# The first head's picks gathered in two halves, and its scores searched in PSUM

## The chip, the cores and the metric

The kernel runs on all 8 cores of one Trainium2 chip. Each core computes 64 of the 512 tokens, with no exchange between cores. The metric is the device time in microseconds (us) of the slowest core.

## The reference

One layer of a decoder: a token mixer (an RWKV-7 branch and a latent-attention branch, merged by gates), and behind it a product-key expert layer (PEER). The change lies in the expert layer, which is this, cut to what matters:

```python
def peer_ffn(hn, peer_w_query, peer_sub_keys, peer_u, peer_v):   # T = 512 tokens, D = 1024
    q = (xt @ peer_w_query).reshape(T, PEER_HEADS, 2, D_QUERY // 2)            # 8 heads
    sc = jnp.einsum("thpd,hpnd->thpn", q, peer_sub_keys)                       # 2 x 128 keys
    s_top, i_top = lax.top_k(sc, PEER_TOPK)                                    # 16 of 128, twice
    cand_s = (s_top[:, :, 0, :, None] + s_top[:, :, 1, None, :]).reshape(T, PEER_HEADS, 256)
    cand_i = (i_top[:, :, 0, :, None] * N_KEYS + i_top[:, :, 1, None, :]).reshape(T, PEER_HEADS, 256)
    best_s, best_pos = lax.top_k(cand_s, PEER_TOPK)                            # 16 of 256
    expert_idx = jnp.take_along_axis(cand_i, best_pos, axis=-1)                # row numbers, < 16384
    gates = jax.nn.softmax(best_s, axis=-1)
    ...
        u = peer_u[idx]
        act = jax.nn.gelu(jnp.einsum("td,ted->te", x_blk, u), approximate=False)
        return jnp.einsum("te,ted->td", g * act, peer_v[idx])
```

The layer's output is h + peer_ffn(RMSNorm(h)). Each token picks 8 x 16 = 128 experts, and each pick needs one row of `peer_u` and one of `peer_v`, 4 KB each.

## The kernel before

The program is written engine by engine, with semaphores set by hand; each engine executes its own list in the order written. There are two phases: `phase_trunk` (the mixer, up to h) and `phase_peer` (the expert layer), with a barrier between them. Nothing in the first is changed.

In `phase_peer` the 64 tokens of a core fill 128 partitions twice over: partitions 0 to 63 hold the tokens with the first four heads, 64 to 127 the same tokens with the last four. So four rounds l = 0 to 3 (`HL`), called heads here, do all eight. For each head:

- TensorE: `queries` (L1574), a transposition `turn_queries` (L1584), and `scores` (L1593), which writes 2 x 128 scores per partition to PSUM bank 3 or 4 by turns.
- ScalarE copies the scores from PSUM to the SBUF tile `sc` (L1659).
- VectorE waits for that copy and searches. `best_of` (L1691 to L1695) takes the eight largest (`max`), their places (`max_index`), strikes them out (`match_replace`), and takes the next eight and their places. It does this for both lists of 128, forms the 16 x 16 sums `cand` (L1708), and does it again on these 256. What comes out is `best_i`, 16 positions. L1714 to L1722 turn these into row numbers `index`: high and low four bits of a position, a comparison with 0 to 15, a product with the key numbers and a sum, once for each of the two lists (L1718 to L1720), and the product-sum of both (L1721). `link` makes each of these wait for the one before it. The last raises `picks_ready`.
- GpSimd (POOL) waits for `picks_ready` and issues one indirect DMA for each pick j (L1768): 128 rows of 8 KB (u and v side by side in `peer_uv`), 1 MB, into one of 19 slots (`rows`). There are 64 picks. The first ten slots are free from the start; pick 10 waits for the last head's queries (`q_done`), pick 18 for the last scores (`sc_done`), since those slots hold their weights, and from pick 19 on each waits until the slot's old row is used (`row_used`). The last two picks are fetched in halves (L1774).
- After all four heads VectorE goes through the picks: a dot product of 1024 elements (L1748), and the weight from ScalarE's gelu and the gate (L1741). TensorE multiplies the row's v by it and sums in PSUM (L1628), and raises `row_used`.

The order of the work around the change is thus set by three hand-written lists: VectorE's (search of head 0, 1, 2, 3, then dots), POOL's (picks 0 to 63), and the queue of 16 DMA engines that the picks share.

Of the kernel before, what the change touches and what calls it, by code (L numbers as in the profile page):

```python
# [20 lines left out]
ALU = mybir.AluOpType  # L21
ACT = mybir.ActivationFunctionType
AX = mybir.AxisListType
# [1497 lines left out]
def phase_peer(nc, k, io):  # L1521
# [22 lines left out]
    iota = k.const("iota").unsqueeze(1).to_broadcast([P, TOPK, TOPK])  # L1544
    with nc.Block() as block:
# [16 lines left out]
        def _(pe):  # L1562
# [24 lines left out]
            def scores(l):  # L1587
                pe.wait_ge(qT_out, l + 1)
                if l >= 2:
                    pe.wait_ge(sc_out, l - 1)  # L1590
# [43 lines left out]
        def _(act):  # L1634
# [13 lines left out]
            for l in range(HL):  # L1648
# [9 lines left out]
                act.wait_ge(sc_done, l + 1)  # L1658
                act.activation(sc[:, l].rearrange("p s n -> p (s n)"), ps[:, 3 + l % 2, 0:2 * NK], ACT.Copy).then_inc(sc_out, 1)  # L1659
                if l == 0:  # L1660
                    act.wait_ge(rep_done, 1)
                    act.activation(xrep.rearrange("p (b n) -> p b n", b=2), ps[:, 5:7], ACT.Copy).then_inc(rep_out, 1)
# [11 lines left out]
        def _(dve):  # L1674
# [14 lines left out]
            def best_of(lists):  # L1689

                for stage in (lambda s, v, i, r: dve.max(v[:, 0:8], s),  # L1691
# [3 lines left out]
                              lambda s, v, i, r: dve.max_index(i[:, 8:16], v[:, 8:16], r)):  # L1695
# [6 lines left out]

            for l in range(HL):
                own = slice(l * TOPK, (l + 1) * TOPK)
                dve.wait_ge(sc_out, l + 1)
                best_of([(sc[:, l, s], top[:, s], top_i[:, s], rest[:, s]) for s in range(2)])
# [4 lines left out]
                best_of([(cand, best, best_i, cand_rest)])  # L1711
                dve.tensor_scalar(gates[:, own], best, best[:, 0:1], None, ALU.subtract).then_inc(gate_in, 1)

                link(dve.tensor_scalar(pos[:, 0], best_i, 4, None, ALU.logical_shift_right))  # L1714
                link(dve.tensor_scalar(pos[:, 1], best_i, 15, None, ALU.bitwise_and))
                link(dve.tensor_copy(posf[:, :, :], pos[:, :, :]))
                for s in range(2):
                    link(dve.tensor_tensor(hit[:, s], posf[:, s].unsqueeze(2).to_broadcast([P, TOPK, TOPK]), iota, ALU.is_equal))  # L1718
                    link(dve.tensor_tensor(hit[:, s], hit[:, s], keyf[:, s].unsqueeze(1).to_broadcast([P, TOPK, TOPK]), ALU.mult))  # L1719
                    link(dve.tensor_reduce(picked[:, s], hit[:, s], AX.X, ALU.add))  # L1720
                link(dve.scalar_tensor_tensor(index_f[:, own], picked[:, 0], float(NK), picked[:, 1], ALU.mult, ALU.add))  # L1721
# [199 lines left out]
```

## Time and profile before

| | |
|---|---|
| time, median of 3 runs | 516.41 us (515.52 to 518.52) |
| the profiled execution's own time | 516.24 us |
| its span, first to last instruction, slowest core (core 0) | 514.4 us |
| spans of cores 0 to 7 | 514.4, 506.6, 513.1, 510.0, 513.7, 506.1, 513.6, 506.1 us |
| busy in the span: TensorE, VectorE, ScalarE, POOL | 74%, 60%, 29%, 24% |
| packets of the gathers (software DMA queue) | 67.11 MB, 38.2% of 16 engines' span |
| HBM read | 110.24 MB, 215 GB/s over the span |

Times within a span count from the core's first instruction. Core 0 is in the expert phase from about 282 us on, searches from 294 to 334 us, and works through the picks from 335 to 511 us. A timeline row gives start, duration, engine, line, operation, what is written and read, and in brackets the idle time before it with what ended it. "arena" is the one SBUF array that holds all tiles, "ps" is PSUM.

### The profile page before, as it was taken

What the parts mean: (1) busy time and instruction counts of PE and PEld (TensorE: products, weight loads), DVE (VectorE), ACT (ScalarE), POOL (GpSimd) and SP (SyncE); (2) the same over time, 40 slices, a digit from 0 to 9 for tenths busy, and PEclk for the clock granted to TensorE, in tenths of its full rate; (3) what the DMA queues carried; (4) which work ended last, traced back from release to release, by engine and by line L of the source; (5) the groups of instructions that cost most, each with busy time, mean ns of one, the idle gap of its engine ahead of it and who ended that gap; (6) DMA issues with size and microseconds to landing.
All of it is one profiled execution on the core that took longest, in us unless ns stands there. A gap on an engine that the chain in (4) does not pass through costs nothing. (4 is left out here: it accounts for less than half of the span.)

```text
span 514.4 us, 9191 instructions; the slowest of 8 cores (506.1 to 514.4 us)
## 1 busy us (share of the span) xinstructions
PE 379.3 (74%) x3744; PEld 173.3 (34%) x3744; DVE 307.3 (60%) x671; ACT 147.3 (29%) x319; POOL 124.6 (24%) x125
## 2 busy tenths in 40 slices
PE   1998979888799587889986885066666566666656
PEld 0555434478457366545532432011111011111111
DVE  2588859947824478466542399996454444454444
ACT  3268792434446444212120213111000000000000
POOL 3860000000592000000000027348444334340000
PEclk9998989998999855599999889569555555555566
DMA  8725233150415522422699419999999999999994
GB/s 237 233 61 187 82 124 114 51 184 5 129 50 196 177 84 84 164 92 75 238 310 326 191 26 311 326 345 343 343 341 348 318 330 347 340 348 344 338 321 176
DMA packets 20346, 111.10 MB, mean 216 GB/s; under 512 B 2480, under 2 KB 2864, under 8 KB 10064
## 3 DMA queue, kind: packets, MB, share of 16 engines
q0 software_dynamic: 9504, 67.11, 38.2%
q1 hardware_dynamic: 10384, 43.17, 25.0%
q8 instruction: 30, 0.49, 0.4%
q10 hardware_dynamic: 416, 0.23, 0.2%
q14 instruction: 12, 0.10, 0.1%
HBM read 110.24 MB, written 0.26 MB: 215 GB/s over the span
## 5 line engine op out<-in xcount | busy, mean ns | idle before, releaser
L1628 PE MATMUL ps<-arena 128*64 128x512 f32 x256 | 112.4, 979 | 81.4 <-DVE arena L1741 81.4
L1748 DVE CUSTOM_DVE_ANT_0 arena<-arena 128x1024 f32<-128x1024 f32 x64 | 78.4, 1225 | 79.7 <-DMA arena<-in_peer_uv_dram,arena 79.5
L1768 POOL DMA_INDIRECT arena<-in_peer_uv_dram,arena x62 | 71.3, 1150 | 223.4 <-DVE arena L1722 146.7
L1628 PEld LDWEIGHTS ps<-arena 128*64 128x64 f32 x256 | 20.7, 193 | 173.1 <-issue 173.1
L1667 ACT ACTIVATE arena<-arena 128x1 f32<-128x1 f32 x64 | 13.0, 203 | 162.1 <-DVE arena L1748 162.1
L451 PE MATMUL ps<-arena 128*128 128x65 f16 (+2 forms) x408 | 52.3, 289 | 5.4 <-DVE arena L1152 5.4
L1514 POOL TENSOR_TENSOR arena<-arena,consts 128x512 f32<-128x512 f32 x20 | 25.7, 1316 | 94.2 <-PE ps L495 76.1
L451 PEld LDWEIGHTS ps<-arena 128*128 128x128 f16 (+1 forms) x408 | 26.7, 101 | 33.9 <-issue 10.4
L587 PE MATMUL ps<-arena 64*64 64x64 f32 x1152 | 29.4, 267 | 11.2 <-issue 4.9
L587 PEld LDWEIGHTS ps<-arena 64*64 64x64 f32 x1152 | 26.1, 176 | 23.6 <-issue 14.7
L467 PE MATMUL ps<-arena 128*128 128x512 f32 x48 | 23.4, 645 | 10.5 <-DVE arena L1161 10.5
L1378 DVE TENSOR_TENSOR arena<-ps,arena 128x512 f32<-128x512 f32 x16 | 11.1, 692 | 28.3 <-PE ps L587 28.2
L1152 DVE SCALAR_TENSOR_TENSOR arena<-arena 128x1024 f16<-128x1024 f32 (+1 forms) x18 | 20.4, 1132 | 8.6 <-ACT arena L918 8.6
L1092 ACT ACTIVATE arena<-ps 128x512 f32<-128x512 f32 x20 | 11.9, 596 | 37.5 <-PE ps L587 33.1
L1741 DVE TENSOR_SCALAR arena<-consts,arena 128x64 f32<-128x64 f32 x64 | 19.8, 310 | 0.0
L918 ACT ACTIVATE arena<-arena 128x1024 f16<-128x1024 f32 (+1 forms) x18 | 17.5, 978 | 3.8 <-DMA arena<-in_w_in_dram 3.8
L1574 PE MATMUL ps<-arena 128*64 128x512 f32 x64 | 17.8, 707 | 0.0
L1027 ACT ACTIVATE arena<-arena 64x256 f32<-64x256 f32 x40 | 16.6, 415 | 3.9 <-DVE arena L1314 3.2
L467 PEld LDWEIGHTS ps<-arena 128*128 128x128 f32 x48 | 9.7, 207 | 21.9 <-DVE arena L1161 11.0
L785 PE MATMUL ps<-arena 128*64 128x512 f32 x64 | 16.8, 613 | 0.0
L567 PE MATMUL ps<-arena 64*64 64x64 f32 x256 | 13.0, 268 | 2.4 <-DVE arena L1425 2.3
L567 PEld LDWEIGHTS ps<-arena 64*64 64x64 f32 x256 | 11.7, 178 | 8.0 <-issue 8.0
(310 smaller groups left out, 538.4 us busy)
## 6 DMA issues: line engine op xcount, KB each, us to landing
arena<-in_w_in_dram SPq DMA_DIRECT2D x19, 512.0 KB, 4.2
arena<-in_w_gate_dram SPq DMA_DIRECT2D x8, 1024.0 KB, 8.2
arena<-in_w_q_dram SPq DMA_DIRECT2D x8, 1024.0 KB, 17.7
arena<-in_w_out_dram SPq DMA_DIRECT2D x8, 512.0 KB, 5.7
arena<-in_xT_dram SPq DMA_DIRECT2D x8, 256.0 KB, 7.1
arena<-in_mla_w_o_dram SPq DMA_DIRECT2D x4, 512.0 KB, 7.0
arena<-in_rw_w_o_dram SPq DMA_DIRECT2D x4, 512.0 KB, 4.0
arena<-in_peer_uv_dram,arena POOLq DMA_INDIRECT x66, 46.8
```

Source lines behind the costliest of these rows:

```text
L451: last = pe.matmul(ps[0:m, bank_of(name), 0:cols.stop - cols.start], w[:, part_of(name), f, 0:m], xs[:, f, cols], start=f == 0 and w is w_ ...
L467: last = pe.matmul(ps[:, bank_of(TILES[n])], ring[n % NRAW][:, f], xw[:, f], start=f == 0, stop=f == KT - 1)
L567: last = pe.matmul(ps[HALF[e], bank_, q * C:(q + 1) * C], stationary[HALF[e], s_at + q], moving[HALF[e], m_at + q], start=True, stop=True)
L587: last = pe.matmul(ps[out, bank_ + b, i * C:(i + 1) * C], stationary[rows, s_at + q], moving[rows, m_at + q], start=True, stop=True)
L918: act.activation(w_hi[:, part_of(name), :, 0:tile_m(name)], tile_raw(name), ACT.Copy, scale=SCALE).then_inc(w_hi_ready, 1)
L1152: dve.scalar_tensor_tensor(w_lo[:, part_of(name), :, 0:m], tile_raw(name), SCALE, w_hi[:, part_of(name), :, 0:m], ALU.mult, ALU.subtract). ...
L1514: pool.tensor_tensor(group(dst, g), group(AabT, g), level_mask(f"level{level}_t", slice(0, P), GP), ALU.mult).then_inc(level_ready, 1)
L1574: last = pe.matmul(ps[HALF[b], 1 + l % 2], hwT[:, i, HALF[b]], k.w_q[l][b][:, i], start=i == 0, stop=i == 3)
L1628: last = pe.matmul(ps[HALF[b], 5 + b], weights[:, j % 4], rows[s][:, D + b * T:D + (b + 1) * T], start=False, stop=j == PICKS - 1)
L1741: dve.tensor_scalar(weights[:, j % 4], fold, acts[:, j:j + 1], gates[:, j:j + 1], ALU.mult, ALU.mult).then_inc(weight_ready, 1)
L1748: dve.tensor_tensor_reduce(junk, rows[s][:, 0:D], xrep, 1.0, 0.0, ALU.mult, ALU.add, dots[:, j:j + 1]).then_inc(dot_done, 1)
L1768: pool.indirect_dma_start(rows[s], None, io["peer_uv"], bass.IndirectOffsetOnAxis(ap=index[:, j:j + 1], axis=0)).then_inc(row_ld[s], 16)
```

## The change

Three things change. The scores of head 0 are no longer copied to SBUF: VectorE waits for `sc_done` and searches bank 3 of PSUM itself, and TensorE, before it writes head 2's scores to that bank, waits for `picks_ready` 1 instead of the copy. The search of head 0's 256 sums is cut in two: after the first eight, their positions are turned into row numbers at once and `picks_ready` is raised, and the second eight are searched after that and raise it again; POOL waits at pick 0, at pick 8, and at picks 16, 32 and 48. And the code that makes row numbers (now `rows_of`) does both lists in one instruction each, for all heads.

```diff
--- before.py
+++ after.py
@@ -1541,7 +1541,7 @@
     NROWS = len(rows)
     ps = k.ps
     fold = k.const("fold_twice")[:, 0:C]
-    iota = k.const("iota").unsqueeze(1).to_broadcast([P, TOPK, TOPK])
+    iota = k.const("iota").unsqueeze(1).unsqueeze(1)
     with nc.Block() as block:
         sq_done, hw_ready, hT_done, hT_out, ss_done, rt_ready, rstd_ready, hn_ready = map(
             k.sem, ("sq_done", "hw_ready", "hT_done", "hT_out0", "ss_done", "rt_ready", "rstd_ready", "hn_ready"))
@@ -1586,8 +1586,10 @@
 
             def scores(l):
                 pe.wait_ge(qT_out, l + 1)
-                if l >= 2:
-                    pe.wait_ge(sc_out, l - 1)
+                if l == 2:
+                    pe.wait_ge(picks_ready, 1)
+                if l == 3:
+                    pe.wait_ge(sc_out, 1)
                 for i in range(4):
                     half, side = divmod(i, 2)
                     last = pe.matmul(ps[HALF[half], 3 + l % 2, side * NK:(side + 1) * NK], qT[:, l % 2, i], k.subk[:, 4 * l + i], start=True, stop=True)
@@ -1655,9 +1657,10 @@
                     if l >= 2:
                         act.wait_ge(sc_done, l - 1)
                     act.activation(qT[:, l % 2].rearrange("p i t -> p (i t)"), ps[:, 7, 0:4 * C], ACT.Copy).then_inc(qT_out, 1)
-                act.wait_ge(sc_done, l + 1)
-                act.activation(sc[:, l].rearrange("p s n -> p (s n)"), ps[:, 3 + l % 2, 0:2 * NK], ACT.Copy).then_inc(sc_out, 1)
-                if l == 0:
+                if l:
+                    act.wait_ge(sc_done, l + 1)
+                    act.activation(sc[:, l].rearrange("p s n -> p (s n)"), ps[:, 3 + l % 2, 0:2 * NK], ACT.Copy).then_inc(sc_out, 1)
+                else:
                     act.wait_ge(rep_done, 1)
                     act.activation(xrep.rearrange("p (b n) -> p b n", b=2), ps[:, 5:7], ACT.Copy).then_inc(rep_out, 1)
             for l in range(HL):
@@ -1686,13 +1689,13 @@
             dve.wait_ge(qT_done, 1)
             dve.tensor_copy(qT[:, 0].rearrange("p i t -> p (i t)"), ps[:, 7, 0:4 * C]).then_inc(qT_out, 1)
 
-            def best_of(lists):
+            def best_of(lists, part_=slice(0, 5)):
 
                 for stage in (lambda s, v, i, r: dve.max(v[:, 0:8], s),
                               lambda s, v, i, r: dve.max_index(i[:, 0:8], v[:, 0:8], s),
                               lambda s, v, i, r: dve.match_replace(r, v[:, 0:8], s, -3.0e38),
                               lambda s, v, i, r: dve.max(v[:, 8:16], r),
-                              lambda s, v, i, r: dve.max_index(i[:, 8:16], v[:, 8:16], r)):
+                              lambda s, v, i, r: dve.max_index(i[:, 8:16], v[:, 8:16], r))[part_]:
                     for one in lists[:-1]:
                         link_later(stage(*one))
                     link(stage(*lists[-1]))
@@ -1700,26 +1703,43 @@
             def link_later(ins):
                 return ins
 
+            def rows_of(l, first, n):
+
+                at_, own = slice(first, first + n), slice(l * TOPK + first, l * TOPK + first + n)
+                grid = [P, 2, n, TOPK]
+                link(dve.tensor_scalar(pos[:, 0, at_], best_i[:, at_], 4, None, ALU.logical_shift_right))
+                link(dve.tensor_scalar(pos[:, 1, at_], best_i[:, at_], 15, None, ALU.bitwise_and))
+                link(dve.tensor_copy(posf[:, :, at_], pos[:, :, at_]))
+                link(dve.tensor_tensor(hit[:, :, at_], posf[:, :, at_].unsqueeze(3).to_broadcast(grid), iota.to_broadcast(grid), ALU.is_equal))
+                link(dve.tensor_tensor(hit[:, :, at_], hit[:, :, at_], keyf.unsqueeze(2).to_broadcast(grid), ALU.mult))
+                link(dve.tensor_reduce(picked[:, :, at_], hit[:, :, at_], AX.X, ALU.add))
+                link(dve.scalar_tensor_tensor(index_f[:, own], picked[:, 0, at_], float(NK), picked[:, 1, at_], ALU.mult, ALU.add))
+                dve.tensor_copy(index[:, own], index_f[:, own]).then_inc(picks_ready, 1)
+
             for l in range(HL):
                 own = slice(l * TOPK, (l + 1) * TOPK)
-                dve.wait_ge(sc_out, l + 1)
-                best_of([(sc[:, l, s], top[:, s], top_i[:, s], rest[:, s]) for s in range(2)])
+                if l:
+                    dve.wait_ge(sc_out, l)
+                    lists = [sc[:, l, s] for s in range(2)]
+                else:
+                    dve.wait_ge(sc_done, 1)
+                    lists = [ps[:, 3, s * NK:(s + 1) * NK] for s in range(2)]
+                best_of([(lists[s], top[:, s], top_i[:, s], rest[:, s]) for s in range(2)])
                 link(dve.tensor_copy(keyf[:, :, :], top_i[:, :, :]))
                 link(dve.tensor_tensor(cand.rearrange("p (a b) -> p a b", a=TOPK),
                                        top[:, 0].unsqueeze(2).to_broadcast([P, TOPK, TOPK]),
                                        top[:, 1].unsqueeze(1).to_broadcast([P, TOPK, TOPK]), ALU.add))
-                best_of([(cand, best, best_i, cand_rest)])
-                dve.tensor_scalar(gates[:, own], best, best[:, 0:1], None, ALU.subtract).then_inc(gate_in, 1)
-
-                link(dve.tensor_scalar(pos[:, 0], best_i, 4, None, ALU.logical_shift_right))
-                link(dve.tensor_scalar(pos[:, 1], best_i, 15, None, ALU.bitwise_and))
-                link(dve.tensor_copy(posf[:, :, :], pos[:, :, :]))
-                for s in range(2):
-                    link(dve.tensor_tensor(hit[:, s], posf[:, s].unsqueeze(2).to_broadcast([P, TOPK, TOPK]), iota, ALU.is_equal))
-                    link(dve.tensor_tensor(hit[:, s], hit[:, s], keyf[:, s].unsqueeze(1).to_broadcast([P, TOPK, TOPK]), ALU.mult))
-                    link(dve.tensor_reduce(picked[:, s], hit[:, s], AX.X, ALU.add))
-                link(dve.scalar_tensor_tensor(index_f[:, own], picked[:, 0], float(NK), picked[:, 1], ALU.mult, ALU.add))
-                dve.tensor_copy(index[:, own], index_f[:, own]).then_inc(picks_ready, 1)
+                if l:
+                    best_of([(cand, best, best_i, cand_rest)])
+                    dve.tensor_scalar(gates[:, own], best, best[:, 0:1], None, ALU.subtract).then_inc(gate_in, 1)
+                    rows_of(l, 0, TOPK)
+                else:
+
+                    best_of([(cand, best, best_i, cand_rest)], slice(0, 2))
+                    rows_of(l, 0, TOPK // 2)
+                    best_of([(cand, best, best_i, cand_rest)], slice(2, 5))
+                    dve.tensor_scalar(gates[:, own], best, best[:, 0:1], None, ALU.subtract).then_inc(gate_in, 1)
+                    rows_of(l, TOPK // 2, TOPK // 2)
             for side in range(2):
                 link(dve.tensor_scalar(split_f[:, side], index_f[:, WHOLE:], 2.0, float(side), ALU.mult, ALU.add))
             dve.tensor_copy(split_index[:, :, :], split_f[:, :, :]).then_inc(split_ready, 1)
@@ -1755,8 +1775,12 @@
         @block.gpsimd
         def _(pool):
             for j in range(PICKS):
-                if j % TOPK == 0:
-                    pool.wait_ge(picks_ready, j // TOPK + 1)
+                if j == 0:
+                    pool.wait_ge(picks_ready, 1)
+                if j == TOPK // 2:
+                    pool.wait_ge(picks_ready, 2)
+                if j and j % TOPK == 0:
+                    pool.wait_ge(picks_ready, j // TOPK + 2)
                 s, _ = row_slot(j)
                 if j == len(early):
                     pool.wait_ge(q_done, HL)
```

VectorE around the first `picks_ready`, before. This is head 0, from the places of the first eight among the 256 sums to the last instruction of the row numbers:

```order
L1692 MAX_INDEX arena<-arena 128x8
L1693 MATCH_REPLACE arena<-arena 128x256
L1694 MAX arena<-arena 128x8
L1695 MAX_INDEX arena<-arena 128x8
L1712 TENSOR_SCALAR arena<-arena 128x16
L1714 TENSOR_SCALAR arena<-arena 128x16
L1715 TENSOR_SCALAR arena<-arena 128x16
L1716 CAST arena<-arena 128x32
L1718 TENSOR_TENSOR arena<-arena,consts 128x256
L1719 TENSOR_TENSOR arena<-arena 128x256
L1720 TENSOR_REDUCE arena<-arena 128x16
```

L1718 to L1720 then come once more, and L1721 and L1722 end the head. The same place in the changed kernel; L1717 is the first that raises `picks_ready`:

```order
L1695 MAX_INDEX arena<-arena 128x8
L1710 TENSOR_SCALAR arena<-arena 128x8
L1711 TENSOR_SCALAR arena<-arena 128x8
L1712 CAST arena<-arena 128x2x8
L1713 TENSOR_TENSOR arena<-arena,consts 128x2x128
L1714 TENSOR_TENSOR arena<-arena 128x2x128
L1715 TENSOR_REDUCE arena<-arena 128x2x8
L1716 SCALAR_TENSOR_TENSOR arena<-arena 128x8
L1717 CAST arena<-arena 128x8
L1696 MATCH_REPLACE arena<-arena 128x256
L1697 MAX arena<-arena 128x8
L1698 MAX_INDEX arena<-arena 128x8
```

The second search of the sums (three instructions, and the gate's subtraction behind it) has moved from ahead of the row numbers to behind the first eight of them, and eight instructions stand between, where thirteen stood after it; a second set of eight follows.

POOL from its first pick on, before. The semaphores have the names that their numbers had in the first phase: `trunk_vec_ld` is `picks_ready`, `trunk_gate_ld2` is `q_done`, `trunk_gate_ld6` is `sc_done`:

```order
L1768 DMA arena<-in_peer_uv_dram,arena 128x2048 [waits trunk_vec_ld]
L1768 DMA arena<-in_peer_uv_dram,arena 128x2048 x9
L1768 DMA arena<-in_peer_uv_dram,arena 128x2048 [waits trunk_gate_ld2]
L1768 DMA arena<-in_peer_uv_dram,arena 128x2048 x5
L1768 DMA arena<-in_peer_uv_dram,arena 128x2048 [waits trunk_vec_ld]
```

And in the changed kernel:

```order
L1792 DMA arena<-in_peer_uv_dram,arena 128x2048 [waits trunk_vec_ld]
L1792 DMA arena<-in_peer_uv_dram,arena 128x2048 x7
L1792 DMA arena<-in_peer_uv_dram,arena 128x2048 [waits trunk_vec_ld]
L1792 DMA arena<-in_peer_uv_dram,arena 128x2048
L1792 DMA arena<-in_peer_uv_dram,arena 128x2048 [waits trunk_gate_ld2]
L1792 DMA arena<-in_peer_uv_dram,arena 128x2048 x5
```

One wait is added, at pick 8; no DMA is added, removed or put in another place.

## Rows read from the trace of the kernel before

**Rows 1.** The page, 40 equal slices of 12.9 us: busy tenths of the DMA engines

```profile
DMA  8725233150415522422699419999999999999994
```

**Rows 2.** Windows, core 0: stretch, us, busy us of each engine, PEclk, DMA share, GB/s

```profile
293.60:303.75 10.15, 8.90 (x47) 4.00 (x45) 9.33 (x39) 2.51 (x5) 0.00 (x0) 0.89 0.00 0
303.75:313.80 10.05, 8.02 (x43) 3.12 (x39) 9.28 (x40) 2.14 (x4) 7.62 (x8) 0.94 0.66 209
313.80:335.00 21.20, 2.58 (x20) 1.55 (x20) 19.58 (x85) 4.46 (x12) 10.43 (x12) 0.70 0.99 313
360.00:400.00 40.00, 25.40 (x52) 4.21 (x52) 19.34 (x40) 2.64 (x13) 16.60 (x14) 0.50 0.99 343
```

**Rows 3.** The chain of waits, core 0: start, us, what (x merged)

```profile
338.11 3.70 PE ps L1628 x8
...
357.16 48.74 DMA arena<-in_peer_uv_dram,arena
```

**Rows 4.** Gathers (L1768) and dots (L1748), by core: core 0 dots; core 1; core 4

```profile
L1748 DVE CUSTOM_DVE_ANT_0 arena<-arena x64: 1223/1225/1227, 335.1 to 505.5; 128x1024 f32<-128x1024 f32 x64
...
L1768 POOL DMA_INDIRECT arena<-in_peer_uv_dram,arena x62: 933/1045/1614, 299.2 to 443.9; - x62
L1748 DVE CUSTOM_DVE_ANT_0 arena<-arena x64: 1224/1226/1227, 330.3 to 498.3; 128x1024 f32<-128x1024 f32 x64
...
L1768 POOL DMA_INDIRECT arena<-in_peer_uv_dram,arena x62: 932/1072/1982, 305.0 to 451.4; - x62
L1748 DVE CUSTOM_DVE_ANT_0 arena<-arena x64: 1224/1225/1227, 342.5 to 506.4; 128x1024 f32<-128x1024 f32 x64
```

**Rows 5.** Timeline of POOL, core 0

```profile
304.05 1.19 POOL L1768 DMA_INDIRECT arena<-in_peer_uv_dram,arena  x1 [146.43 <-DVE arena L1722]
305.54 0.94 POOL L1768 DMA_INDIRECT arena<-in_peer_uv_dram,arena  x1 [0.30 <-issue]
...
340.36 0.94 POOL L1768 DMA_INDIRECT arena<-in_peer_uv_dram,arena  x1 [12.78 <-PE ps L1628]
```

**Rows 6.** Timeline of ScalarE and VectorE, core 0, head 0

```profile
293.25 0.38 ACT L1659 ACTIVATE arena<-ps 128x256 f32<-128x256 f32 x1 [7.42 <-PE ps L1593]
293.66 0.49 DVE L1691 MAX8 arena<-arena 128x8 f32<-128x128 f32 x2 [1.26 <-ACT arena L1659]
...
298.34 0.09 DVE L1693 MATCH_VALUE_LOAD arena<-arena 128x8 f32 x1
...
300.00 0.17 DVE L1714 TENSOR_SCALAR arena<-arena 128x16 uint32<-128x16 uint32 x1
...
300.62 0.42 DVE L1718 TENSOR_TENSOR arena<-arena,consts 128x256 f32<-128x256 f32 x1
...
302.00 0.43 DVE L1718 TENSOR_TENSOR arena<-arena,consts 128x256 f32<-128x256 f32 x1
...
303.37 0.17 DVE L1721 SCALAR_TENSOR_TENSOR arena<-arena 128x16 f32<-128x16 f32 x1
303.58 0.17 DVE L1722 CAST arena<-arena 128x16 uint32<-128x16 f32 x1
```

**Rows 7.** Timeline of VectorE, core 0: sources in PSUM and in SBUF

```profile
270.63 0.42 DVE L1466 TENSOR_TENSOR arena<-ps,arena 128x256 f32<-128x256 f32 x1 [3.91 <-PE ps L869]
271.09 0.42 DVE L1467 TENSOR_TENSOR arena<-arena 128x256 f32<-128x256 f32 x1
...
280.32 0.69 DVE L1472 TENSOR_TENSOR arena<-ps,arena 128x512 f32<-128x512 f32 x1 [7.43 <-PE ps L902]
...
290.03 0.75 DVE L1685 TENSOR_SCALAR arena<-ps,small 128x512 f32<-128x512 f32 x1 [4.95 <-PE ps L1574]
```

**Rows 8.** Timelines: TensorE of core 0; ScalarE of core 5; ScalarE of core 4

```profile
309.36 3.61 PE L1574 MATMUL ps<-arena 128*64 128x512 f32 x16
...
314.20 0.69 ACT L1653 ACTIVATE arena<-ps,small 128x512 f32<-128x512 f32 x1 [10.46 <-DMA arena<-in_w_gate_dram]
...
330.44 0.38 ACT L1659 ACTIVATE arena<-ps 128x256 f32<-128x256 f32 x1 [11.55 <-DMA arena<-in_w_gate_dram]
```

## The prediction

> **What bounds the kernel now.** I read the page's slices first, then windows over the expert phase, then the chain, then the other cores. In the slices the DMA engines are at 9 tenths or more from slice 25 to slice 39, the last 195 us but the very end [rows 1]. The windows show the edge: nothing moves from 293.60 to 303.75 us while VectorE is busy 9.33 of 10.15 us; in the next 10.05 us the share is 0.66, so the engines are full from about 303.75 + 0.34 x 10.05 = 307.2 us on; then 0.99 [rows 2]. The reader should see an idle queue, a search, and then a full queue to the end. In the full stretch TensorE is busy 25.40 of 40 us and VectorE 19.34 [rows 2]: neither bounds it. A pick is 128 x 8 KB = 1.049 MB, at 343 GB/s [rows 2] one every 3.06 us, and 64 of them take 196 us: 307.2 + 196 = 503, where the last dots stand (505.5) [rows 4]. So the time is the start of the gathers, plus a fixed amount of transfer, plus a tail.
>
> The chain tells it otherwise: it runs through the whole search, the first dots and TensorE's first products (338.11), then a reissue of slots, then a DMA of 48.74 us [rows 3]. A DMA of 48.74 us is one that stood behind 48.74 / 3.06 = 16 picks. The chain follows an issue into a queue that was full anyway, so it doesn't show what a later issue would cost. The other cores do. Core 1 issues its first gather at 299.2 and starts its last dot at 498.3: 199.1 us. Core 4: 305.0 to 506.4, 201.4 us. Core 0: 304.05 to 505.5, 201.4 us. And core 4's first dot comes at 342.5, 37.5 us after its first gather, where core 0 has 335.1 - 304.05 = 31.1; those 6.4 us aren't seen at its end [rows 4, 5]. The end goes with the first gather, not with the end of the search.
>
> **The copy that goes.** ScalarE starts the copy at 293.25, the first MAX8 at 293.66 [rows 6]. Without it VectorE starts where ScalarE did: 0.41 us gained, all on the path, since the queue is idle. ScalarE goes on to its next wait earlier, which gives nothing: it waits for TensorE there.
>
> **Six reads move to PSUM** (two `max`, two `max_index`, two `match_replace`; the later two `max` read the SBUF tile `rest`). The trace has no search in PSUM. The nearest rows: a sum of 256 elements with one source in PSUM takes 0.42, with both in SBUF 0.42; of 512 elements with PSUM, 0.69 and, in another operation, 0.75 [rows 7]. I take 0, the like-for-like pair. Bounds: 6 x (0.75 - 0.69) = 0.36 us more, and as much less, since a cheaper PSUM read isn't excluded either. The Trainium skill (VectorE: DVE Perf Modes, the TRN2 errata) has a fixed part of 58 cycles for a VectorE instruction from SBUF and 120 from PSUM, at 0.96 GHz. By that the six would cost an estimated 6 x 62 / 0.96 = 0.39 us more and the whole gain would be 3.05 us; the pair of 0.42 us in this trace doesn't show that difference.
>
> **The first eight.** Before, from the start of the second search (298.34) to the end of L1722 (303.58 + 0.17 = 303.75) are 5.41 us [rows 6]. Now the eight row-number instructions stand there. Their steps, start to start: three small ones 300.00 to 300.62, 0.62; one set of three on 256 elements 300.62 to 302.00, 1.38 (2 lists x 8 picks x 16 = 256 again, so one set does both lists); the last two from 303.37 to 303.75, 0.38. Sum 2.38 us [rows 6]. Gain 5.41 - 2.38 = 3.03. Two uncertainties: small ones on 8 instead of 16 columns can only be as fast or a little faster (0 to 0.05 us each, 5 of them); the three big ones have patterns of one dimension more and a source repeated within them, which no row shows in this form; between 0 and the price of a 512-element row, 3 x (0.69 - 0.42) = 0.81 us more. I take 0, since repeated sources already run at 0.42 in L1718.
>
> **Start of the gathers.** 0.41 + 3.03 = 3.44 us: `picks_ready` at 300.31 instead of 303.75, first gather at 300.61 instead of 304.05 [rows 5], engines full from about 303.8 instead of 307.2.
>
> **The wait at pick 8.** Behind it in POOL's list stand all other gathers. The second eight are ready after the second search and gate (298.34 to 300.00, 1.66) and another 2.38: 4.04 us after the first. POOL needs 7 x 1.24 + 1.5 = 10.2 us to issue the first eight [rows 5], so it doesn't wait; if it did, eight picks give the queue 24.5 us.
>
> **The rest of the search.** Head 0 ends 2 x 2.38 - (303.75 - 300.00) - 0.41 = 0.60 us later than before. In each of heads 1 to 3 two sets of three (0.46 each) become one set on 512 elements, 0.69 + 0.04 = 0.73: 3 x (0.92 - 0.73) = 0.57 us less [rows 6, 7]. The first dot comes 1.1 us earlier (334.0). This hides behind the queue: 19 slots hold 58 us of transfer, so the reissue must come by about 303.8 + 58 = 362; it came at 340.36 [rows 5] and would come at 339.2. On core 4 the cover is less by 6.4 us, still over 15.
>
> **TensorE's new wait.** Head 2's scores wait for `picks_ready` 1, at 300.3. They come just before the last queries, which start at 309.36 [rows 8]: nothing is held. Those end at 313.0, and pick 10 needs them; it would now be issued at 300.61 + 0.25 + 10 x 1.24 = 313.3, so still no wait, with ten picks in the queue as cover.
>
> **The sum.** All of it but 3.44 us is off the path. The profiled execution took 516.24 us (span 514.4 and 1.8 around it): 516.24 - 3.44 = 512.8. The median of the runs is 0.17 above: 513.0 us, a gain of 0.67%.
>
> **Rivals.**
> (a) The chain is right and the end of the search sets the end, through dots and slots. Then the gain is the 1.1 us of the first dot: 515.3. For it: the chain [rows 3]. Against it: core 4's 6.4 us [rows 4], and 20 us of cover. The same time comes out, roughly, if the price of the new forms is at its dear end: 3.44 - 0.36 - 0.81 = 2.3 us, 514.1.
> (b) The early start is paid back by the queue. From 313.80 to 335.00 it moves 313 GB/s and later 343 [rows 2]. If it is VectorE's search that slows it, 3.44 us more lie beside it, at 9%: 0.3 us. If it is POOL's dense issue of 19 gathers, nothing changes, since there are as many. 513.3 at most; it decides nothing by itself.
> (c) Slower: holds. On core 5 ScalarE's L1653 starts 10.46 us late, on core 4 L1659 11.55 us late, each put down to a weight load that had long landed [rows 8]; both fall after the queue is full. So something that engines need, I suppose their instructions, comes slowly beside the gathers. With the change more of heads 1 to 3 on TensorE and ScalarE lies beside a full queue. The place is pick 10, which needs the last queries. Ten picks last from 303.8 to 334.4 and an issue takes 3.2 us to fill the engines, so the queries may come by 331.2, 18.2 us late. Two holds in a row (22.0 us) would make the queue run dry for 3.8 us: 516.41 - 3.44 + 3.8 = 516.8, even. From there each further hold counts: with half of a third, 5 us, 521.8. Against it: no core shows more than one such hold before its last queries. The Trainium skill (Runtime: NRT & Kernel Launch, Instruction fetch mechanics) says that the sequencer fetches the next page while it executes the current one and that the cost of a page boundary is mostly hidden. By that rule (c) has no place and the sum stays at 3.44; the holds of about 11 us here don't fit with it, if they are fetches.
> (d) The first gathers are held by the DVE search that now runs beside them, until head 0 is through (304.4): first gather at 304.65, 0.6 us later than before: 517.0. Against it: POOL issues beside the search of head 1 in 0.94 us each without a gap [rows 5].
>
> **Numbers.** The forecast 0.76; (a) with the dear forms 0.13; (d) 0.05, (c) 0.06 ((b) lies within the forecast). The forecast's own range is 512.0 to 514.2: the bounds of the forms (+0.36 + 0.81, -0.36 - 0.25) with a little for the median of a few runs, which spread over 3 us before. What a measurement of this kernel can tell from no change is about 0.5%, 2.6 us; the forecast lies only 0.8 beyond it. Faster by more: nine tenths of the forecast, 0.68, and a little of (a), 0.70. Within 0.5%: the rest of both, (d) and half of (c): 0.25. Slower: 0.05. The range to hold 8 in 10: 511.5 to 515.8.
>
> **What would show it.** First gather of core 0 near 300.6 and 7.4 us after the first MAX8's new start, which itself stands 0.03 us behind the scores; last dot near 502.1; the same distance of 199 to 202 us between both on every core; the DMA engines idle no longer than 300.6; MAX8, FIND_INDEX8 and MATCH_REPLACE8 on PSUM within 0.06 us of 0.49 for two, 0.28 and 0.28; the 128x2x128 forms 0.42; no gap in POOL's issues at pick 8. Wrong if the distance from first gather to last dot grows by 3 us, or if the distance stays and the first gather is not early.

## The result, and the profile after

| | before | after |
|---|---|---|
| time, median, first timing (7 and 7 runs) | 516.95 us | 514.31 us, ratio 0.995 (0.993 to 0.9971) |
| time, median, second timing (18 and 7 runs) | 517.52 us | 513.88 us, ratio 0.9931 (0.9905 to 0.9957) |
| profiled execution's own time, span | 516.24, 514.4 us | 515.59, 513.8 us |
| spans of cores 0 to 7 in it | above | 500.4, 509.3, 510.9, 508.6, 513.8, 507.7, 511.8, 505.6 us |
| slowest core in it | 0 | 4 |

Some executions are slower, with a lower granted clock on the cores of one die (one of 529.52 us after the change, with 0.71 to 0.75 on cores 4 to 7); the ratios and the mean spans below leave them out. Both timings together, weighted by their intervals, give 0.9943, give or take 0.0016: 2.9 us less (2.1 to 3.8). 3.44 us were forecast. The two profiled executions differ by 0.65 us only, and the slowest core is another, so the spans say little; the stretches have to be read one by one.

The page of the changed kernel, busy tenths of the DMA engines in 40 slices of the span: the queue fills in the same slice as before [rows 1] and stays full to the same slice.

```profile
DMA  8825232250324622422689719999999999999994
```

The timeline of core 4, the slowest now: TensorE's scores of head 0, VectorE's search up to the first eight row numbers, POOL's first gathers.

```profile
295.43 0.66 PE L1595 MATMUL ps<-arena 128*64 128x128 f32 x8 [0.61 <-DVE arena L1690]
...
296.13 0.50 DVE L1694 MAX8 arena<-ps 128x8 f32<-128x128 f32 x2 [0.85 <-PE ps L1595]
296.66 0.09 DVE L1695 MATCH_VALUE_LOAD arena<-arena,ps 128x8 f32 x1
296.74 0.29 DVE L1695 FIND_INDEX8 arena<-arena,ps 128x8 uint32<-128x128 f32 x1
...
297.67 0.28 DVE L1696 MATCH_REPLACE8 arena<-arena,ps 128x128 f32<-128x128 f32 x1
...
299.16 0.18 DVE L1728 CAST arena<-arena 128x32 f32<-128x32 uint32 x1
...
300.83 0.17 DVE L1710 TENSOR_SCALAR arena<-arena 128x8 uint32<-128x8 uint32 x1
...
301.45 0.42 DVE L1713 TENSOR_TENSOR arena<-arena,consts 128x256 f32<-128x256 f32 x1
...
303.03 0.17 DVE L1717 CAST arena<-arena 128x8 uint32<-128x8 f32 x1
...
303.49 1.19 POOL L1792 DMA_INDIRECT arena<-in_peer_uv_dram,arena  x1 [145.06 <-DVE arena L1717]
...
312.43 0.93 POOL L1792 DMA_INDIRECT arena<-in_peer_uv_dram,arena  x1 [0.31 <-issue]
313.66 0.94 POOL L1792 DMA_INDIRECT arena<-in_peer_uv_dram,arena  x1 [0.30 <-issue]
```

The scores start at 295.43 and the first gather at 303.49: 8.06 us. Before, the scores started at 292.55 on core 0 and the first gather at 304.05 [rows 5]: 11.50.

```profile
292.55 0.66 PE L1593 MATMUL ps<-arena 128*64 128x128 f32 x8 [0.61 <-DVE arena L1687]
```

All eight cores show 11.50 or 11.51 before and 8.06 to 8.08 after. MAX8 starts 0.04 us behind the scores' end; from its start to the CAST of L1728 are 3.03 us, from PSUM, where they were 3.01 from SBUF. The last row of core 4's timeline is pick 8 (its first gather is pick 0), behind the new wait, after the usual 0.30 us.

Gathers (L1792) and dots (L1768), first and last start, cores 0 and 4:

```profile
L1792 POOL DMA_INDIRECT arena<-in_peer_uv_dram,arena x62: 933/1074/1982, 294.6 to 437.0; - x62
L1768 DVE CUSTOM_DVE_ANT_0 arena<-arena x64: 1224/1225/1227, 328.0 to 492.9; 128x1024 f32<-128x1024 f32 x64
...
L1792 POOL DMA_INDIRECT arena<-in_peer_uv_dram,arena x62: 932/1070/1980, 303.5 to 450.6; - x62
L1768 DVE CUSTOM_DVE_ANT_0 arena<-arena x64: 1224/1226/1227, 337.0 to 504.7; 128x1024 f32<-128x1024 f32 x64
```

First gather to last dot: 198.3 and 201.2 us here; over the eight cores 198.3 to 202.2, mean 200.66, where before they were 199.1 to 202.0, mean 200.57 [rows 4, 5]. Nothing that the gathers gained at the front was given back behind. What did move is the stage ahead of the change: on the slowest core the scores began 295.43 - 292.55 = 2.9 us later than on the slowest core before, in code that is the same. 2.88 later, 3.44 shorter, 0.04 less from the first gather to the end of the span (210.35 and 210.31): 0.6 us less in the span, 514.4 to 513.8. That start lay between 287.0 and 293.5 us over the cores before and between 286.5 and 295.4 after. The time is that of the slowest of eight such draws, so two single executions can't show a gain of 3 us, and medians of seven show it with 1 us of scatter.

### The profile page after: what moved, and what is told of

Read it like the earlier page. It is cut to its first block and busy times, and to the rows that moved or that the text cites. A ratio compares the mean times of both kernels' runs of the same rounds, so it can differ in the third digit from the quotient of the medians.

```text
span 513.8 us, 9186 instructions; the slowest of 8 cores (500.4 to 513.8 us)
## 1 busy us (share of the span) xinstructions
PE 379.0 (74%) x3744; PEld 172.3 (34%) x3744; DVE 306.8 (60%) x667; ACT 146.7 (29%) x318; POOL 124.6 (24%) x125
## 5 line engine op out<-in xcount | busy, mean ns | idle before, releaser
L1792 POOL DMA_INDIRECT arena<-in_peer_uv_dram,arena x62 | 71.5, 1153 | 221.6 <-DVE arena L1717 145.1
L1768 DVE CUSTOM_DVE_ANT_0 arena<-arena 128x1024 f32<-128x1024 f32 x64 | 78.4, 1225 | 77.1 <-DMA arena<-in_peer_uv_dram,arena 76.9
## 6 DMA issues: line engine op xcount, KB each, us to landing
arena<-in_w_q_dram SPq DMA_DIRECT2D x8, 1024.0 KB, 17.4
```

The lines of the kernel that those rows point to most:

```text
L1768: dve.tensor_tensor_reduce(junk, rows[s][:, 0:D], xrep, 1.0, 0.0, ALU.mult, ALU.add, dots[:, j:j + 1]).then_inc(dot_done, 1)
L1792: pool.indirect_dma_start(rows[s], None, io["peer_uv"], bass.IndirectOffsetOnAxis(ap=index[:, j:j + 1], axis=0)).then_inc(row_ld[s], 16)
```

## The experiments

Each was timed beside the kernel before, and a cut in the code is marked by "...". Theory A is that of the prediction: the end stands some 200 us behind the first gather, whatever the search does after it. Theory B is its rival (a): the end of the search sets the end. Ratios are against the kernel before; "changed kernel" is 0.9943. "Mean span" is that of the eight cores, averaged over the executions of one timing: it scatters less than the time, which is that of the slowest core.

**The changed kernel again** (`again`).

> The changed kernel once more, timed beside the kernel before. Theory A (the end stands a fixed 199 to 202 us behind the first gather, so what the start gains the end gains): 3.4 us less than before, ratio 0.9933, with first scores to first gather 8.1 us (11.5 before) on every core. Theory B (the end of the search, which moved by 1.1 us, sets the end): ratio 0.998. If the ratio is again near 0.995 while scores to gather is 3.4 us shorter and gather to last dot unchanged, the missing 0.9 us is scatter of the stage ahead of the change, which differed by 2.9 us between the two profiled executions.

Ratio 0.9931 (0.9905 to 0.9957), median 513.88. Scores to first gather 8.07 us (mean of 8 cores), first gather to last dot 200.15. B's 0.998 is outside. The mean span is 507.35 us, where the kernel before has 511.12: 3.8 us less, give or take 0.8. Nothing of the 3.4 us is missing here.

**Head 0 whole** (`whole`): its search and row numbers as in the other heads, POOL without the wait at pick 8.

```diff
-                if l:
+                if True:
                     best_of([(cand, best, best_i, cand_rest)])
```

> The changed kernel with head 0 not split: all sixteen picks are searched, then turned into row numbers in one go, as in the other heads; PSUM source and one instruction for both lists stay. Theory A: the first gather comes later by the second search and gate, 1.66 us, and by three instructions on 512 instead of 256 elements, 3 x 0.27 = 0.81: 2.47 us. Scores to first gather 10.5 us; time 1.0 us less than before, ratio 0.998. Theory B: the search ends 1.6 us earlier than in the changed kernel (one set of row numbers less: 2.38 less 0.81), so the time would be 1.6 us lower than the changed kernel's, ratio 0.994.

Scores to first gather 10.55 us: 2.48 later than in the changed kernel, where 2.47 were worked out. Ratio 0.9967 (0.9947 to 0.9987): A's 0.998 is inside, B's 0.994 just outside. By the times of the slowest core the split alone is worth 0.0024, give or take 0.0026, which could be nothing. The mean spans show it: 509.88 us against 507.35 in `again`, which was timed beside it, 2.5 us, give or take 0.8. B had this kernel 1.6 us below the changed one.

**Head 0's scores copied again** (`copy`): the split and the one set for both lists stay.

```diff
...
-                    dve.wait_ge(sc_done, 1)
-                    lists = [ps[:, 3, s * NK:(s + 1) * NK] for s in range(2)]
+                dve.wait_ge(sc_out, l + 1)
+                lists = [sc[:, l, s] for s in range(2)]
```

> The changed kernel with head 0's scores copied to SBUF by ScalarE again, as the other heads' are, and searched there; the split and the one instruction for both lists stay. Theory A: first gather 0.41 us later, the copy, plus or minus what the six searching instructions cost more or less from PSUM: in the changed kernel's trace they take 0.50, 0.29 and 0.28 us where before they took 0.49, 0.28 and 0.28, so nothing. Scores to first gather 8.5 us, ratio to before 0.994 (0.4 us above the changed kernel, less than the timing can tell). Theory B (end of the search sets the end): the search ends 0.41 later too, ratio 0.9987. A rule of 62 cycles more for a read from PSUM would give 0.41 - 0.39 = 0.02 us: scores to first gather 8.1.

Scores to first gather 8.45 us, 0.39 more: the copy was worth 0.41 and reading from PSUM costs 0.02 in all. This is a price of this very search, from SBUF and from PSUM in otherwise equal kernels. Ratio 0.9933 (0.9909 to 0.9958), not to be told from the changed kernel.

**The lists one by one again** (`lists`).

```diff
-                ...
-                link(dve.tensor_reduce(picked[:, :, at_], hit[:, :, at_], AX.X, ALU.add))
+                for s_ in range(2):
+                    ...
+                    link(dve.tensor_reduce(picked[:, s_, at_], hit[:, s_, at_], AX.X, ALU.add))
```

> The changed kernel with the row numbers made list by list again: twice three instructions on 128 elements for head 0's eights, on 256 for the other heads. Theory A: only head 0's first eight are on the path: six of about 0.28 + 0.04 instead of three of 0.46, 0.54 us more, scores to first gather 8.6 us; ratio 0.994. Theory B: the search ends 2 x 0.54 + 1.71 = 2.8 us later than in the changed kernel, ratio 0.9985.

Scores to first gather 8.64 us, 0.57 more. Ratio 0.9945 (0.9925 to 0.9965): B's 0.9985 is outside, though the first dot came 2.6 us later after the first gather than in the changed kernel (36.8 against 34.2 us, means).

**Ten us before the first picks** (`late_first`), and **ten us behind them** (`late_second`). The same instructions, 20 in number, in two places:

```diff
                     best_of([(cand, best, best_i, cand_rest)], slice(0, 2))
+                    for _ in range(20):                                       # late_first
+                        link(dve.match_replace(cand_rest, best[:, 0:8], cand, -3.0e38))
                     rows_of(l, 0, TOPK // 2)
+                    for _ in range(20):                                       # late_second
+                        link(dve.match_replace(cand_rest, best[:, 0:8], cand, -3.0e38))
```

> The changed kernel with 20 further match_replace of the 256 sums (0.50 us each, result not used) before the first eight row numbers: the first gather, and all behind it, 10.0 us later. Theory A (the start of the gathers sets the end one for one): time 10.0 us above the changed kernel's, 6.5 above before, ratio 1.0126. Theory B (the end of the search): the same 10.0, so this run measures the slope and not the rival; a slope under one, because the gathers have room to catch up, would show as less than 10.

> The same 20 instructions, moved behind the first eight row numbers: the first gather is where the changed kernel has it, the second eight picks, the other heads and the dots all come 10.0 us later. Theory A: POOL waits a few us at pick 8 and the end doesn't move, since eight picks keep the queue busy for 24.5 us and 19 slots for 58: time as the changed kernel, ratio 0.993. Theory B: 10.0 us above the changed kernel, ratio 1.0126.

Ahead of the first picks they moved the first gather by 10.43 us (a step is 0.52, not 0.50) and the ratio to 1.011 (1.0091 to 1.0128), 8.6 us above the changed kernel. Behind them, the ratio stayed at 0.9946 (0.9928 to 0.9964), where B has 1.0126. The mean spans of the two are 517.34 and 507.72 us, 9.6 apart, give or take 1.5. This pair decides between A and B: the delay of VectorE's whole list is the same in both, only the place against the first `picks_ready` differs. POOL's timeline of core 3, the slowest of `late_second`, picks 7, 8 and 19, and two windows (columns as in rows 2):

```profile
310.06 0.94 POOL L1794 DMA_INDIRECT arena<-in_peer_uv_dram,arena  x1 [0.27 <-issue]
315.68 0.94 POOL L1794 DMA_INDIRECT arena<-in_peer_uv_dram,arena  x1 [4.68 <-DVE arena L1717]
...
350.21 0.94 POOL L1794 DMA_INDIRECT arena<-in_peer_uv_dram,arena  x1 [21.53 <-PE ps L1630]
...
310.00:315.00 5.00, 4.22 (x27) 1.66 (x23) 4.62 (x17) 1.07 (x2) 0.94 (x1) 1.00 1.01 295
330.00:335.00 5.00, 0.00 (x0) 0.00 (x0) 4.66 (x17) 0.31 (x2) 0.00 (x0) 0.50 0.97 347
```

POOL waits 4.68 us for the second eight, with the DMA share at 1.01 during the wait: the first eight picks cover it. Its next long wait ends 10 us later than it otherwise would, and the queue still doesn't run dry.

**Twenty us before the first picks** (`later_first`): the loop of `late_first` with 40 instead of 20. It was run because 8.6 of 10.4 us left open whether a fifth is caught up behind.

> The changed kernel with 40 instead of 20 further match_replace before the first eight row numbers. Twenty of them moved the first gather by 10.45 us and the time by 8.6 us, 1.3 either way. If the end follows the first gather one for one (theory A), 40 move it by 20.9 us and the time by as much: 20.9 above the changed kernel, ratio 0.9943 + 0.0404 = 1.035. If the stretch behind can catch up a fifth, as the 8.6 of 10.45 would have it: 17 us above, ratio 1.027, with first gather to last dot 4 us shorter than 200.4.

Ratio 1.036 (1.0333 to 1.0388), 0.0417 x 516.95 = 21.6 us above the changed kernel for a first gather 20.9 us later, and first gather to last dot 200.3 us. Nothing is caught up; that 8.6 was less than 10.4 was scatter.

**Thirty us before the dots** (`late_dots`): 60 such instructions behind the last head.

> 60 such instructions, 30 us, behind the last head's picks, ahead of the dots: all 64 picks are known in time, but the slots come back 30 us later. Theory A with its cover of 19 slots: first dot near 364 us on a core whose engines are full from 303.8, POOL's 20th gather near 369, the engines full again 3.2 us later, where the queue ran out at 303.8 + 58.1 = 361.9: dry for about 10 us, time 10 us above the changed kernel, ratio 1.013. If the cover were unlimited: 0.993. Theory B: 30 us above, ratio 1.051.

Ratio 1.0151 (1.0129 to 1.0172), 10.8 us above the changed kernel. Core 6, the slowest: POOL's first gather and its twentieth, then windows.

```profile
302.42 1.18 POOL L1794 DMA_INDIRECT arena<-in_peer_uv_dram,arena  x1 [142.64 <-DVE arena L1717]
...
374.32 0.94 POOL L1794 DMA_INDIRECT arena<-in_peer_uv_dram,arena  x1 [45.83 <-PE ps L1630]
...
330.00:335.00 5.00, 0.00 (x0) 0.00 (x0) 4.62 (x16) 1.55 (x3) 0.00 (x0) 0.50 0.99 349
335.00:340.00 5.00, 0.00 (x0) 0.00 (x0) 4.69 (x18) 0.04 (x1) 0.00 (x0) 0.50 1.02 347
...
360.00:365.00 5.00, 0.00 (x0) 0.00 (x0) 4.69 (x19) 0.00 (x0) 0.00 (x0) 0.50 0.94 388
365.00:370.00 5.00, 0.00 (x0) 0.00 (x0) 4.65 (x20) 0.00 (x0) 0.00 (x0) 0.50 0.03 13
370.00:375.00 5.00, 2.92 (x8) 1.00 (x10) 4.86 (x12) 0.81 (x4) 0.68 (x1) 0.50 0.00 0
375.00:380.00 5.00, 4.40 (x18) 0.85 (x15) 4.73 (x10) 0.61 (x3) 3.56 (x5) 0.99 0.83 244
380.00:390.00 10.00, 7.56 (x30) 1.59 (x28) 10.00 (x24) 1.42 (x8) 7.87 (x8) 1.00 0.99 290
```

The share falls at about 364.7 (0.94 of the window) and is back at about 375.9: 11 us dry. So the 19 slots keep the engines busy until 62.3 us after the first gather, against 58.1 + 3.2 = 61.3 in the prediction. A second thing stands in the windows at 330 to 340: VectorE at 4.6 of 5 us in search instructions, POOL at rest, and the queue at 347 to 349 GB/s. VectorE's search beside the queue doesn't slow it.

**The square, and pick 0 ahead** (`square`, `pick0`): earlier first gathers than the changed kernel's. The eight largest of the 16 x 16 sums come from the eight largest of each list, and the largest one is the sum of the two largest.

```diff
+                if l == 0:
+                    square, eight = cand_rest[:, 0:64], slice(0, 8)
+                    link(dve.tensor_copy(keyf[:, :, eight], top_i[:, :, eight]))
+                    # pick0 only: row number of the two largest, raises picks_ready for pick 0
+                    link(dve.scalar_tensor_tensor(index_f[:, 0:1], keyf[:, 0, 0:1], float(NK), keyf[:, 1, 0:1], ALU.mult, ALU.add))
+                    dve.tensor_copy(index[:, 0:1], index_f[:, 0:1]).then_inc(picks_ready, 1)
+                    ...
+                    best_of([(square, best, best_i, cand_rest)], slice(0, 2))
+                    rows_of(l, 1, 7, 8)                                       # square: rows_of(l, 0, 8, 8)
+                    best_of([(lists[s], top[:, s], top_i[:, s], rest[:, s]) for s in range(2)], slice(2, 5))
```

> A further step: the eight largest of the 256 sums can only be sums of the eight largest of each list, so they are searched in the 8 x 8 square of these before the lists' second eight are searched at all; head 2's scores wait for the second picks. Between scores and first picks go away: match_replace, max, max_index on two lists (0.65 + 0.52 + 0.66 = 1.83 us), and MAX8, FIND_INDEX8, the sum and the three of the row numbers work on 64 and 128 instead of 256 elements (about 0.17 less each for the first three, 0.14 for the others: 0.9 us). Theory A: first gather 2.7 us earlier than in the changed kernel, scores to gather 5.4 us, time 6.1 us less than before, ratio 0.988. Theory B: the search ends 2 us later than in the changed kernel, time 0.9 us more than before, ratio 1.002.

> The square, and pick 0 ahead of it: the largest sum is the sum of the two largest, so its row number is ready after the lists' first max and max_index: 0.53 + 0.65 + 0.21 + 0.21 + 0.17 = 1.8 us after the scores, first gather at 2.1 + 0.7 = 2.8 us from the start of the scores' products (8.1 in the changed kernel). Picks 1 to 7 follow at 5.8. Theory A, if one gather in the queue already fills the engines for its 3 us: 5.3 us less than the changed kernel, 8.7 less than before, ratio 0.983; if a single gather doesn't (the engines are full 3.2 us after a first issue, with three issued by then), between that and the square's: ratio 0.983 to 0.988. Theory B: as the square, 1.002.

`square`: scores to first gather 5.22 us, ratio 0.9862 (0.9833 to 0.9891), median 509.72. `pick0`: 2.75 us, ratio 0.9827 (0.9798 to 0.9856), median 507.7 us, first gather to last dot 200.85. It beats both kernels, by 9 us the one before. Timeline of `pick0`, core 6, its slowest: scores, pick 0's row number, picks 0 to 2.

```profile
292.65 0.66 PE L1595 MATMUL ps<-arena 128*64 128x128 f32 x8 [0.61 <-DVE arena L1690]
...
294.95 0.15 DVE L1732 CAST arena<-arena 128x1 uint32<-128x1 f32 x1
...
295.40 1.18 POOL L1803 DMA_INDIRECT arena<-in_peer_uv_dram,arena  x1 [138.73 <-DVE arena L1732]
298.15 0.94 POOL L1803 DMA_INDIRECT arena<-in_peer_uv_dram,arena  x1 [1.57 <-DVE arena L1717]
299.40 0.94 POOL L1803 DMA_INDIRECT arena<-in_peer_uv_dram,arena  x1 [0.30 <-issue]
```

POOL waits 1.57 us for the seven picks behind, and it costs nothing to be seen: the DMA share of this core is 0.97 from 300 to 305 us, so one gather of 1 MB fills the engines for as long.

All kernels in one line: with x the change of scores to first gather against 11.50 us, and y = (ratio - 1) x 516.9.

| kernel | x, us | y, us |
|---|---|---|
| changed (both timings) | -3.4 | -2.9 |
| whole | -1.0 | -1.7 |
| copy | -3.1 | -3.5 |
| lists | -2.9 | -2.8 |
| late_second | -3.4 | -2.8 |
| square | -6.3 | -7.1 |
| pick0 | -8.8 | -8.9 |
| late_first | 7.0 | 5.7 |
| later_first | 17.4 | 18.6 |

A straight line through these nine has a slope of 1.03 and meets x = 0 at -0.1 us; single kernels lie about 0.7 us off it, `late_first` the most, with 1.4. With the mean spans in place of the times (for the changed kernel those of `again`) the slope is 0.99, the line meets x = 0 at 0.0, and the kernels lie 0.4 us off it. `late_dots` (x = -3.4, y = 7.8) is the one off the line, and it is the one whose queue ran dry.

## Why the prediction was right or wrong

The time, 514.31 and 513.88 us, was inside the range; 513.0 was 1.3 and 0.9 us too low. In the second timing that is the kernel before, which stood at 517.52 us there and not at the 516.41 that the forecast set out from; the difference between the two was 3.6 us. By its steps:

- **What bounds the kernel.** Right. Start of the gathers, a fixed transfer, a tail: the slope of 1.03 over 26 us of shift shows it. The chain of waits, which in the changed kernel again runs through the search and the first dots, was rightly not believed: ten us more of that very work (`late_second`) are worth nothing.
- **The copy, 0.41.** Right: 0.39 with its counter-term.
- **PSUM, taken as 0, 0.36 either way.** Right: 0.02 us more for six instructions (0.50 and 0.29 us where there were 0.49 and 0.28). The rule of 58 and 120 cycles in the Trainium skill (VectorE: DVE Perf Modes, the TRN2 errata) would have made it 0.39, and the copy worth nothing; for MAX8, FIND_INDEX8 and MATCH_REPLACE8 the measurement is otherwise and decides.
- **The first eight, 3.03.** Right: the eight instructions take 300.83 to 303.20, 2.37 us against 2.38, and the forms with one dimension more take 0.42 as the plain ones. The dear end, 0.81, was not needed.
- **Start of the gathers, 3.44.** Right as a difference: 11.50 to 8.06. Wrong as a place: "near 300.6 on core 0, last dot near 502.1" was 294.6 and 492.9 there, and 303.5 and 504.7 on the slowest core. The step that failed is the silent one that the stage ahead stays where the one profiled execution had it. Its end, where the scores start, scatters by 9 us over the cores and by 3 us between the slowest cores of executions (292.2 to 295.4 us over the twelve that were profiled). The same holds for the verdict "faster by over 0.5%" at 0.70: the first timing gave exactly 0.5, the second 0.69%.
- **The wait at pick 8.** Right: 0.30 us, no gap. Even a real wait of 4.68 us there costs nothing.
- **The rest of the search, first dot 1.1 us earlier.** Right: from the scores to the first dot are 42.6 us before and 41.5 after, on the cores where no engine was held.
- **Cover of the dots.** Right in kind and nearly in size: 62.3 us where 61.3 were forecast, from `late_dots`.
- **TensorE's new wait.** Right: head 2's scores aren't late; on core 4 they start at 311.75, 0.47 us behind ScalarE's copy that they need, as every head's do, long after `picks_ready` at 303.20.
- **Rival (a)** falls with `late_second`, `lists` and `again`. **Rival (b)** in its first form, the search slows the queue, falls with the windows of `late_dots`. Its second form, POOL's dense issue, stays open: the rate is 290 GB/s with POOL at 7.87 of 10 us (`late_dots`, 380 to 390), but also 295 with POOL at 0.94 of 5 (`late_second`, 310 to 315), and in `pick0` 300 with TensorE at rest (core 6, 305 to 310). Neither the search nor POOL nor TensorE alone explains the slow start of the queue; its cause stays open. **Rival (d)** falls: POOL's first gather starts 0.29 us behind the CAST's end at 303.20, and the next ones follow 1.24 us apart beside the search.
- **Rival (c)**, the holds, is real but didn't decide. In the changed kernel core 1 shows it worst: ScalarE stood twice, 7.55 and then 0.55 us. (The number in the brackets is the whole idle time. Head 2's scores were ready only at 309.62, so the first of the two is 6.8 us late.)

```profile
316.46 0.38 ACT L1662 ACTIVATE arena<-ps 128x256 f32<-128x256 f32 x1 [7.55 <-DMA arena<-in_w_gate_dram]
317.39 0.69 ACT L1655 ACTIVATE arena<-ps,small 128x512 f32<-128x512 f32 x1 [0.55 <-DMA arena<-in_w_gate_dram]
```

The last queries had ended at 313.05 there, so pick 10 wasn't touched; the first dot came 36.9 us after the first gather instead of 33.4, the last one after 199.6, like everybody's. One working of (c) was loose: the two holds that it quotes [rows 8] also came after the last queries of their cores, so they couldn't have held pick 10. And they are late by less than the prediction took: 10.46 and 11.55 us are idle times, in which the work became ready, the queries of core 5 at 306.73 and the scores of core 4 at 320.06, so that the two came 7.5 and 10.4 us late. Two such holds in a row would be some 18 us and not 22, about what the ten picks cover. The further step showed one that did. TensorE's queries for head 2 and for the last head, ScalarE and POOL of `pick0`, core 6, and two windows:

```profile
301.31 3.61 PE L1574 MATMUL ps<-arena 128*64 128x512 f32 x16
...
315.10 5.69 PE L1574 MATMUL ps<-arena 128*64 128x512 f32 x16
...
311.01 0.69 ACT L1655 ACTIVATE arena<-ps,small 128x512 f32<-128x512 f32 x1 [9.09 <-DMA arena<-in_w_gate_dram]
...
321.07 0.94 POOL L1803 DMA_INDIRECT arena<-in_peer_uv_dram,arena  x1 [11.99 <-PE ps L1574]
...
305.00:310.00 5.00, 0.00 (x0) 0.00 (x0) 4.68 (x22) 0.00 (x0) 3.17 (x4) 0.90 1.00 300
310.00:315.00 5.00, 2.77 (x16) 2.59 (x18) 3.83 (x12) 1.07 (x2) 0.00 (x0) 0.50 1.00 311
```

Head 2's queries end at 304.92 and ScalarE's copy of them starts at 311.01, 6.1 us late. TensorE stands meanwhile, its granted clock falls to 0.50 (1.2 GHz; the window from 310 to 315), and the last head's queries behind it take 5.69 us where head 2's took 3.61. So POOL waits 11.99 us at pick 10, where core 0, without a hold, waits 2.56. It is the mechanism of (c), with one hold, and the DMA share stays at 1.00: ten picks last from about 298.6 to 329, and pick 10 came at 321.07. About 5 us of cover were left.

What the holds are was not tested. They appear once the gathers fill the queue, and in each profiled execution on the cores of one die alone: on cores 4 to 7 in ten of the twelve, on 0 to 3 in the other two (the changed kernel and `later_first`). A cause must explain that too. The longest make ScalarE 13.8 us late (`late_first`, core 5, and `later_first`, core 1), and there too the last dot comes 201.6 and 199.5 us after the first gather. The Trainium skill (Runtime: NRT & Kernel Launch, Instruction fetch mechanics) says that crossing a page boundary is mostly hidden. If the holds are fetches, that is true here of the kernel's time and not of the engine's.

## What to carry to other kernels

When a queue is idle, then full to the end, its first issue sets the end: shorten the path to the first item, not to the last, and issue as soon as one item is known. The first few items buy the time in which the rest are found; how much, is the number in flight times the time of one, and it is worth one run to find where it ends. On eight cores compare stretches (from one event to another, core by core), not spans: here a stretch showed 3.44 us to 0.1 where a median of seven runs scattered by 1. Where only times are at hand, the mean span of the cores shows a small effect sooner than the slowest core does: it told the 2.5 us of the split from nothing.

## What the runs showed of the hardware

- MAX8, FIND_INDEX8 and MATCH_REPLACE8 on 128 elements take 0.50 (two), 0.29 and 0.28 us from PSUM and 0.49, 0.28 and 0.28 from SBUF.
- One indirect gather of 128 rows of 8 KB keeps the 16 DMA engines busy long enough for the next to be issued 2.75 us after it without loss (`pick0`, core 6, DMA share 0.97 from 300 to 305 us); 19 of them last 62.3 us from the first issue.
- Once gathers fill the queue, ScalarE starts work up to 10.4 us (before) and 13.8 us (`late_first`, `later_first`) after it is ready, on the cores of one die in each execution; a start 6.1 us late made POOL wait 11.99 us without a change in the queue's share.
